# Attention shares normalised ahead of their transposes, output in feature columns

### What is the reference?

```python
def block(args):
    qi, ci, start = args
    s = jnp.einsum('bqhd,bkhd->bhqk', qi, k).astype(jnp.float32) * scale
    s = s + ci[..., None] - cum_k
    qpos = start + jnp.arange(Q_BLOCK)
    causal = qpos[:, None] >= kpos[None, :]
    s = jnp.where(causal, s, -jnp.inf)
    pr = jax.nn.softmax(s, axis=-1).astype(v.dtype)
    return jnp.einsum('bhqk,bkhd->bqhd', pr, v)
...
to_model = jnp.einsum('bsnw,nwd->bsnd', branches, w_branch)
```

### What does the change do?

The exponentials are divided by their sum in SBUF, on VectorE, ahead of their transposes (step `pt`). In `fo` the values are the stationary operand and the transposed shares move; the two heads of a pair go to the two column halves of the array and so to the two partition halves of one bank. The output is in rows of features at once, so `foT` and its two steps a layer are gone; ScalarE and VectorE split each `fo` bank into high and low part.

```diff
--- before.py
+++ after.py
@@ -118,8 +118,8 @@
     fill = [[("wide", 0, 1)], fs(0, 0), [("wide", 0, 2)], [("pt", 0, 0)] + fs(0, 1), [("wide", 0, 3), ("wide_out", 0)]]
     fill += [[("pt", 0, 1), ("fo", 0, 0)] + fs(0, 2), [("wide", 1, 0)], [("pt", 0, 2), ("fo", 0, 1)] + fs(0, 3), [("wide", 1, 1)]]
     fill += [[("pt", 0, 3), ("fo", 0, 2)] + fs(1, 0), [("wide", 1, 2)], [("fo", 0, 3), ("pt", 1, 0)] + fs(1, 1)]
-    fill += [[("foT", 0), ("wide", 1, 3), ("wide_out", 1)], [("fo", 1, 0), ("pt", 1, 1)] + fs(1, 2), [("fo", 1, 1), ("pt", 1, 2)] + fs(1, 3) + [("late",)]]
-    fill += [gate(0)[1], [("pt", 1, 3), ("fo", 1, 2)], [("fo", 1, 3)], [("foT", 1)]]
+    fill += [[("wide", 1, 3), ("wide_out", 1)], [("fo", 1, 0), ("pt", 1, 1)] + fs(1, 2), [("fo", 1, 1), ("pt", 1, 2)] + fs(1, 3) + [("late",)]]
+    fill += [gate(0)[1], [("pt", 1, 3), ("fo", 1, 2)], [("fo", 1, 3)]]
     fill += gate(1) + br(0) + [[]] + br(1) + [gate(2)[0], [("oT", 0), ("oT", 1)], gate(2)[1]]
     s += fill[0]
     for i in range(max(len(chain), len(fill) - 1)):
@@ -290,7 +290,6 @@
         fv = at(3072, 1024).rearrange("p (b n) -> p b n", b=2)
         fE = at(4096, 1024).rearrange("p (i j k) -> p i j k", i=2, j=2)
         fP = at(5120, 1024).rearrange("p (i n) -> p i n", i=2)
-        fo = at(6144, 512)
         sq = at(6656, 512)
         ckeys = lnr[:, :].rearrange("p (h t) -> p h t", h=FH)
         cdiag = at(20492, 1024).rearrange("p (h t) -> p h t", h=FH)
@@ -402,6 +401,7 @@
         u_init, x1_ready, x_ready = (sem(n) for n in ("u_init", "x1_ready", "x_ready"))
         fmax_ready, fexp_ready = sem("fmax_ready"), sem("fexp_ready")
         cum_out, ckeys_in, cdiag_in, cmask_added = (sem(n) for n in ("cum_out", "ckeys_in", "cdiag_in", "cmask_added"))
+        shares_ready = sem("shares_ready")
         oss_ready, ors_ready, on_ready = (sem(n) for n in ("oss_ready", "ors_ready", "on_ready"))
         merged_ready, var_ready, rstd_ready = (sem(n) for n in ("merged_ready", "var_ready", "rstd_ready"))
         h1_ready, h2_ready = sem("h1_ready"), sem("h2_ready")
@@ -508,7 +508,7 @@
             return [(L, (0, j)) for j in range(len(GROUPS[0][2]))] if L < DEPTH else []
 
 
-        HI_STEPS = [st for st in FILLS if st[0] in ("hT", "mT", "poolmix", "foT", "oT")]
+        HI_STEPS = [st for st in FILLS if st[0] in ("hT", "mT", "poolmix", "fo", "oT")]
 
         def hi_count(L, step):
             return L * len(HI_STEPS) + HI_STEPS.index(step) + 1
@@ -522,7 +522,9 @@
             if kind == "poolmix":
                 return [brT[:, 0, i, 2 * step[1]:2 * step[1] + 2, :] for i in range(2)]
             b = step[1]
-            return [brT[:, 1 if kind == "foT" else 0, i, :, b * P:(b + 1) * P] for i in range(2)]
+            if kind == "fo":
+                return [brT[:, 1, i, step[2], b * P:(b + 1) * P] for i in range(2)]
+            return [brT[:, 0, i, :, b * P:(b + 1) * P] for i in range(2)]
 
         block = ctx.enter_context(nc.Block())
 
@@ -987,7 +989,7 @@
                             ends[j] = mm(ps2[:, 0:width], fq[rows, hp, b * P:(b + 1) * P], fk[rows, hp, 0:width], start=True, stop=True)
                     elif kind == "pt":
                         _, b, hp = step
-                        pe.wait_ge(fexp_ready, 2 * (L * 8 + b * 4 + hp + 1))
+                        pe.wait_ge(shares_ready, L * 8 + b * 4 + hp + 1)
                         for j in range(2):
                             for kb in range(b + 1):
                                 col = (j * (b + 1) + kb) * P
@@ -996,21 +998,16 @@
                         _, b, hp = step
                         pe.wait_ge(*drained(L, ("pt", b, hp)))
                         pe.wait_ge(*drained(L, ("fv", 1)))
-                        for j in range(2):
-                            hd = 2 * hp + j
-                            for kb in range(b + 1):
+                        for kb in range(b + 1):
+                            for j in range(2):
+                                hd = 2 * hp + j
                                 col = (j * (b + 1) + kb) * P
-                                last = mm(ps[:, j * FD:(j + 1) * FD], fP[:, hp % 2, col:col + P], fv[:, kb, hd * FD:(hd + 1) * FD], start=kb == 0, stop=kb == b)
-                    elif kind == "foT":
-                        b = step[1]
-                        pe.wait_ge(*drained(L, ("fo", b, 3)))
-                        for j in range(4):
-                            last = tp(ps[:, j * P:(j + 1) * P], fo[:, j * P:(j + 1) * P], ident)
+                                last = mm(ps[j * FD:(j + 1) * FD, 0:P], fv[:, kb, hd * FD:(hd + 1) * FD], fP[:, hp % 2, col:col + P], start=kb == 0, stop=kb == b)
                     elif kind == "br":
                         _, n, c, b = step
 
-                        pe.wait_ge(*drained(L, (("foT", 1), ("poolmix", 1), ("oT", 1))[n]))
-                        pe.wait_ge(*drained(L, (("foT", 0), ("poolmix", 0), ("oT", 0))[n]))
+                        pe.wait_ge(*drained(L, (("fo", 1, 3), ("poolmix", 1), ("oT", 1))[n]))
+                        pe.wait_ge(*drained(L, (("fo", 0, 3), ("poolmix", 0), ("oT", 0))[n]))
                         token_major(L, g, range(2 * c, 2 * c + 2), brT[:, 1 if n == 0 else 0], blocks, 4, both or b == 1)
                         last = ends[b]
                     elif kind == "mT":
@@ -1223,8 +1220,6 @@
                             e = fE[:, hp % 2, j, 0:(b + 1) * P]
                             AC(e, e, ACT.Exp, bias=fmax[:, b, hd:hd + 1], accum_out=fsum[:, b, hd:hd + 1]).then_inc(fexp_ready, 1)
                         continue
-                    if kind == "fo":
-                        continue
                     act.wait_ge(*filled(L, step))
                     if step in HI_STEPS:
                         hi, _ = split_target(step)
@@ -1232,6 +1227,8 @@
                             for i in range(2):
                                 g = 2 * step[1] + i
                                 last = AC(hi[:, i, :], ps[:, i * T:(i + 1) * T], ACT.Copy, scale=par[:, Q_PSC + g:Q_PSC + g + 1])
+                        elif kind == "fo":
+                            last = AC(hi, ps[:, 0:P], ACT.Copy)
                         else:
                             scale = {"scale": par[:, Q_NORM:Q_NORM + 1]} if kind == "oT" else {}
                             last = AC(hi, ps.rearrange("p (k t) -> p k t", k=4), ACT.Copy, **scale)
@@ -1574,6 +1571,8 @@
                             for i in range(2):
                                 g = 2 * step[1] + i
                                 last = STT(lo[:, i, :], ps[:, i * T:(i + 1) * T], par[:, Q_PSC + g:Q_PSC + g + 1], hi[:, i, :].bitcast(F32), ALU.mult, ALU.subtract)
+                        elif kind == "fo":
+                            last = TT(lo, ps[:, 0:P], hi.bitcast(F32), ALU.subtract)
                         elif kind == "oT":
                             last = STT(lo, ps.rearrange("p (k t) -> p k t", k=4), par[:, Q_NORM:Q_NORM + 1], hi.bitcast(F32), ALU.mult, ALU.subtract)
                         else:
@@ -1674,14 +1673,15 @@
                             dve.wait_ge(*drained(L, ("fs", b, hp, 0)))
                             dve.wait_ge(*drained(L, step))
                             nc.vector.tensor_reduce(fmax[:, b, 2 * hp:2 * hp + 2], fE[:, hp % 2, :, 0:w], AX_X, ALU.max, negate=True).then_inc(fmax_ready, 1)
-                    elif kind == "fo":
+                    elif kind == "pt":
                         _, b, hp = step
+                        w = (b + 1) * P
                         dve.wait_ge(fexp_ready, 2 * (L * 8 + b * 4 + hp + 1))
                         link(nc.vector.reciprocal(frs[:, b, 2 * hp:2 * hp + 2], fsum[:, b, 2 * hp:2 * hp + 2]))
-                        if b and hp == 0:
-                            dve.wait_ge(*filled(L, ("foT", 0)))
-                        dve.wait_ge(*filled(L, step))
-                        TT(fo[:, hp * P:(hp + 1) * P].rearrange("p (j d) -> p j d", j=2), ps[:, 0:P].rearrange("p (j d) -> p j d", j=2), over(frs[:, b, 2 * hp:2 * hp + 2], FD), ALU.mult).then_inc(done, 1)
+                        for j in range(2):
+                            hd = 2 * hp + j
+                            last = TS(fE[:, hp % 2, j, 0:w], fE[:, hp % 2, j, 0:w], frs[:, b, hd:hd + 1], None, ALU.mult)
+                        last.then_inc(shares_ready, 1)
                     elif kind == "br":
                         _, n, c, b = step
                         cs = slice(c * 512, (c + 1) * 512)
```

### What does the profiler show before the change?

One profiled execution on the slowest core, in us unless ns is written; L12 is line 12 of the kernel. 1 busy time (PEld: TensorE's weight loads), 2 busy tenths in 40 slices (PEclk: granted clock), 3 DMA queues, 4 the chain that ended last, 5 costly groups with the idle time before them and its releaser, 6 DMA issues.

```text
span 1951.9 us, 26793 instructions
## 1 busy us (share of the span) xinstructions
PE 1750.7 (90%) x7328; PEld 1022.8 (52%) x7328; DVE 1385.8 (71%) x3865; ACT 915.1 (47%) x2233; POOL 681.0 (35%) x583
## 2 busy tenths in 40 slices
PE   8999999999999878878799999999999997877776
PEld 7987888554444223223289778875444442322222
DVE  5775477977777777776468745679777777777764
ACT  5555452544445444444355554524444454444443
POOL 0100001444444466655300100024544434566553
PEclk9999999999999999999999999999999999999999
DMA  6533479999999999999945334899999999999997
GB/s 240 166 117 89 145 247 372 415 426 426 427 426 399 421 426 427 427 427 427 409 148 168 99 98 140 291 362 414 427 427 426 426 400 415 425 428 428 428 427 302
DMA packets 106731, 660.63 MB, mean 338 GB/s; under 512 B 11888, under 2 KB 12288, under 8 KB 40064
## 3 DMA queue, kind: packets, MB, share of 16 engines
q0 software_dynamic: 75376, 546.57, 67.0%
q1 hardware_dynamic: 31248, 112.74, 17.2%
HBM read 658.20 MB, written 1.06 MB: 338 GB/s over the span
## 4 chain that ended last, share of the span: by engine, by line
PE 38%; DMA 23%; issue 17%; DVE 13%; ACT 7%; POOL 1%; DVEq 1%; ACTq 0%; POOLq 0%; SPq 0%
PE acc L743 11%; DMA arena<-experts_dram,idxu 10%; DMA cst<-experts_dram,stage 7%; DMA arena<-experts_dram,stage 5%; PE acc L762 4%; PE psum L663 4%; PE psum L664 4%; PE psum L665 3%; PE psum L694 3%; DVE arena L1507 3%; DVE arena L1563 2%; PE psum L726 2%; ACT w_hi_r L1076 1%; DVE arena L1353 1%; PE acc L663 1%
## 5 line engine op out<-in xcount | busy, mean ns | idle before, releaser
L762 PE MATMUL acc<-arena 128*128 128x512 f32 x896 | 439.6, 619 | 119.5 <-ACT arena L1170 119.0
L743 PE MATMUL acc<-arena 128*128 128x512 f32 x896 | 412.0, 601 | 27.9 <-ACT arena L1144 27.3
L629 POOL DMA_INDIRECT arena<-experts_dram,stage x224 | 309.6, 1382 | 219.2 <-PE acc L762 169.3
L1537 DVE CUSTOM_DVE_ANT_0 arena<-arena,h 128x1024 f32<-128x1024 f32 x224 | 274.7, 1226 | 137.1 <-issue 59.9
L762 PEld LDWEIGHTS acc<-arena 128*128 128x128 f32 x896 | 157.0, 192 | 400.1 <-issue 399.9
L611 POOL DMA_INDIRECT arena<-experts_dram,idxu x224 | 247.4, 1105 | 304.2 <-PE acc L743 275.7
L1507 DVE CUSTOM_DVE_ANT_0 arena<-arena,h 128x1024 f32<-128x1024 f32 x224 | 274.5, 1226 | 106.5 <-DMA arena<-experts_dram,idxu 102.4
L743 PEld LDWEIGHTS acc<-arena 128*128 128x128 f32 x896 | 163.3, 189 | 255.5 <-issue 153.8
L1414 DVE TENSOR_TENSOR raw_r<-raw,w_hi_r 128x1024 fp32r<-128x1024 f32 x152 | 180.1, 1222 | 81.6 <-ACT w_hi_r L1076 81.0
L1164 ACT ACTIVATE gel<-dots 128x1 f32<-128x1 f32 x256 | 51.7, 202 | 296.4 <-DVE dots L1537 296.0
L1076 ACT ACTIVATE w_hi_r<-raw 128x1024 fp32r<-128x1024 f32 x152 | 153.9, 1051 | 61.7 <-DMA raw<-weights_dram 56.7
(11 more groups left out here) (292 smaller groups left out, 2775.7 us busy)
## 6 DMA issues: line engine op xcount, KB each, us to landing
raw<-weights_dram SPq DMA_DIRECT2D x168, 512.0 KB, 3.6
arena<-weights_dram SPq DMA_DIRECT2D x20, 512.0 KB, 5.8
w_hi<-weights_dram SPq DMA_DIRECT2D x12, 512.0 KB, 6.6
lnr<-lnrows_dram POOLq DMA_DIRECT2D x4, 1024.0 KB, 6.5
arena<-experts_dram,idxu POOLq DMA_INDIRECT x224, 13.5
arena<-experts_dram,stage POOLq DMA_INDIRECT x224, 13.5
lnr<-cum_dram POOLq DMA_DIRECT2D x2, 1024.0 KB, 9.4
cst<-weights_dram SPq DMA_DIRECT2D x4, 512.0 KB, 5.0
```

What stands on the lines that cost most here:

```text
L629: nc.gpsimd.indirect_dma_start(slots[i % RING][:, :], None, experts[:, :], bass.IndirectOffsetOnAxis(stage[:, i:i + 1], 0)).then_inc(slot_ ...
L743: last = mm(acc[:, c * 512:(c + 1) * 512], diag[:, i % 4, :], slots[n % RING][:, D + c * 512:D + (c + 1) * 512], start=n == 0, stop=n == R ...
L762: last = mm(acc[:, c * 512:(c + 1) * 512], diag[:, i % 4, :], slots[i % RING][:, D + c * 512:D + (c + 1) * 512], start=False, stop=ends)
L1537: nc.vector.tensor_tensor_reduce(slots[i % RING][:, 0:D], slots[i % RING][:, 0:D], h[:, b, :], 1.0, 0.0, ALU.mult, ALU.add, dots[:, i:i + ...
```

### How long did it take before?

| quantity | value |
| --- | --- |
| median of 3 runs | 1956.05 us (1952.19 to 1957.26) |
| profiled execution, span | 1951.9 us |
| TensorE busy | 1750.7 us (90%) |
| VectorE busy | 1385.8 us (71%) |
| ScalarE busy | 915.1 us (47%) |
| chain that ended last | PE 38%, DMA 23%, issue 17%, DVE 13%, ACT 7% |
| 124 to 160 us: PE, DVE, ACT busy | 33.65, 23.20, 17.37 us of 36 |
| 1148 to 1190 us: PE, DVE, ACT busy | 42.00, 18.93, 26.09 us of 42 |

### What was predicted before the run?

The prediction took TensorE to set the pace in both layers' token mixer. With 6 to 8 us lost and 4 to 6 regained, about 1.5 us slower than 1956 us, it forecast 1957.5 us, range 1950 to 1965.

### What happened to the run time?

Run time went up by 1.0%.

| | median | compared with the kernel before |
| --- | --- | --- |
| before | 1956.05 us | |
| after | 1973.96 us (1971.94 to 1978.87) | ratio 1.0102, 95% interval 1.009 to 1.0114 |

The change makes the kernel 1% slower, about 20 us by the ratio. The profiled execution spans 1971.7 us against 1951.9.

A forecast was written before the change was run, and what follows sets the result against it.

The forecast's parts named there:

- TensorE's pace bounds the stretch: Token mixer of both layers: TensorE sets the pace, busy in 37.55 us of the 40 us from 160 to 200.
- TensorE gains 4 to 6 us: Both layers: sixteen closing transposes removed give back about 2.4 us, cheaper value products 4 us.
- the two column halves overlap: Value products: two heads in alternate column halves may overlap, estimated 0.09 us each instead of 0.135, 4 us back.
- The first block loses 0.5 us in three turns: First query block: output waits for a ScalarE copy, delaying next scores and adds; 0.5 us in three turns of a layer.
- The second block loses about 1 us, twice or three times a layer: Second query block: reciprocal and scalings add about 1 us to the exposed exponential, twice or three times a layer.
- The sum: Over both layers: 6 to 8 us lost, 4 to 6 regained, so about 1.5 us slower, within 0.3%.
- every turn waits 1 us, nothing overlaps: Slow case: value products don't overlap and every turn waits 1 us, ending at 1965 us; slower had chance 0.23.

### Why was the prediction wrong?

1957.5 us was forecast, within 0.3% of before, with 1950 to 1965 as the range; the kernel took 1973.96 us.

The main cause of the measured outcome is a wait that the change puts between the exponential and the transposes, paid twice: as idle time of TensorE, and as a lower clock of TensorE in the work that follows. The waits for the scalings are 9.7 us in the first layer and 19.2 us in both; before, one wait of 1.9 us a layer for the exponential stood there. The granted clock stands at half for 34.2 us in the two attentions, before for 6.8. When the waits were filled with idle products, which left VectorE's lateness as it was, the half clock was gone and the kernel took 1961.46 us, 12 us less than the change by the ratios (8 to 16 by their intervals). As 6.8 of the 34.2 us had stood before the change too, I estimate the clock's part of the 20 us lost at 27.4/34.2 of 12, about 10 us. The other 10 are the longer waits (15.5 us more) less what the products save (6.8 us, the first layer's 3.4 taken twice), 8.7 us, with 1 us unexplained.

The Trainium skill ("TensorE: Matmul & The Clock Gate", Part 1, HAM oscillation) describes such a fall from 2.4 to 1.2 GHz after the array's waits, there for DMA, and prices the loss at half of the slow time. Worked out by that rule, 34.2 us cost an estimated 17 us; the run gave back 12, less than the rule. Idle time in the slow stretches doesn't make up the difference, as TensorE was busy for 32 of these 34 us; why it was less is open.

Point by point:

- **TensorE's pace bounds the stretch.** Right: it was busy for 37.55 of 40 us, and each delay of it came through to the end.
- **TensorE gains 4 to 6 us.** Right in direction, a little low: the value products of the first layer went from 6.5 to 4.4 us, and the closing transposes took 1.3 us, 6.8 us if it is taken for both layers. The forecast's own terms, sixteen transposes at 1.3 us for eight (2.6, put at 2.4) and 96 products at 0.045 us less (4.3), already made more than 6. That the two column halves overlap was argued and not shown: the weight loads of 64 columns are shorter too (0.137 us against 0.192), and no run separates the two. The Trainium skill ("TensorEngine Tiling (Array Packing)", Performance Considerations, When to Use Tiling) names this swap of the stationary and the moving operand with column tiling where a dimension is 64; the trace agrees, 0.092 us a record at 128 moved columns against 0.135 at 64. In the kernel without the division this saving didn't show (1953.27 us, ratio 0.9995) until its wait was filled (1947.19 us, ratio 0.9965).
- **The first block loses 0.5 us in three turns.** Right in kind, priced too high: the next adds did start later, but TensorE waited for the scalings only twice, 0.28 and 0.31 us, and its work between 124 and 160 us fell from 33.65 to 33.43 us only.
- **The second block loses about 1 us, twice or three times a layer.** This is the step that failed first. The waits were 2.24, 1.90, 3.42 and 1.60 us, 7.3 us more in the first layer than the 1.9 of before, where 2 to 3 had been counted. The forecast added the reciprocal and the scalings to the end of the exponential (they took 0.15 and 0.61 us), and did not read the order of VectorE's list: there the output drain of the pair before stands ahead of the scalings, and that drain had just been made to wait for ScalarE. With the scalings moved ahead of that drain alone, and nothing left out, the kernel took 1965.74 us, 10 us less by the ratios. With the scalings left out but the wait for VectorE's reciprocal kept in its place it took 1964.7 us, and 1953.27 us with that wait gone as well: the pass through the list costs 10 us by itself, its share of the lower clock included.
- **The sum took a microsecond of waiting as a microsecond of time.** This is the step that failed most. Before the change the granted clock already stood at 0.96 from 160 to 200 us, 3.4 us at half clock soon after the 1.88 us wait for the exponential that the forecast itself had named, and no term was made of it. It was worth about 10 of the 20 us. The dividing done alone in the kernel before, with the old product, shows how far the term can go: its waits for the scalings in the first layer were shorter (6.4 us) than in the changed kernel, its half clock was 54.6 us, and it took 1983.34 us.
- **The bound for "every turn waits 1 us, nothing overlaps", 1965 us,** was no bound: it had neither the order of the list nor the clock. It was also added up too low, as sixteen turns make 16 us and the closing transposes give back 2.6, which is 1969 us. In the same way three losses of 0.5 and two or three of 1 us a layer make 7 to 9 us, and not 6 to 8.

What stays open: why the clock falls for one wait and not for another of like length was not found, and the fine split between waits and clock depends on it. The reordered kernel shows 27.4 us of half clock and the one without scalings 27.3, so their gains hold a share of the clock as well. Whether the change would gain with the reciprocal and scalings placed ahead of every drain and with the waits filled was not tried.

### What carries over to other kernels?

Before a step is put between two engines, read the list of the engine that takes it: what stands ahead of it there, above all a drain that waits for a third engine, can cost as much as the step itself (here about 10 us for the place in the list, and 11 for the scalings). On TensorE price a new wait twice, as idle time and as the lower clock in the work behind it; look at the granted clock of that stretch in the kernel before, where a value under 1.00 beside a wait is a warning. A saving on TensorE can be lost in the same way: without the division the kernel was no faster than before (ratio 0.9995) until its one long wait was filled (0.9965).

### What did the runs show of the hardware?

- In the kernel without the division, TensorE had a gap of 0.94 us and then waited 2.13 us (172.2 to 174.3 us). The granted clock fell to 0.50 during that wait and stayed there for 10.2 us, though TensorE worked without a gap behind it. With six records of idle float32 products (1.56 us) in the wait the clock stayed at 1.00.
- At half clock the transposes stretch too: after the change, four took 1.08 us at 167.18, at a granted clock of 0.50, and 0.63 us at 181.97, at 1.00.
- Two scalings of 128x256 from SBUF to SBUF took 0.61 us on VectorE; one drain of 128x128 from PSUM, a quarter of their elements, took 0.29.
- Value products with 64 stationary columns in alternate column halves: 0.092 us a record for 128 moved columns, 0.135 with 128 stationary columns for 64 moved (4.4 and 6.5 us for 48). The weight loads took 0.137 us and 0.192 us each; eight of them in a row, 0.42 and 0.97 us.
